# NSA's values by groups of four heads, and FOX's evictions one slot later

## The diff under test

In NSA the units are ordered by group: four heads of one group, "slc" and then "win". The probabilities of a unit go into a ring of 16 and are scaled there by GpSimd with gate over sum. For each step (a group of four units, a block of keys) TensorE transposes the four heads' blocks into one bank ("TA"), ScalarE evicts the high part ("EH"), VectorE the low part ("EL"), and two matmuls of 512 columns ("VA") add to a bank that holds one group's output, values as weights, high and low side by side. The compressed values ("OC") open that bank, with one matmul. At the end ScalarE copies the low half ("OX"), VectorE adds ("OXL"), and the sum is split into `oT_h` and `oT_l` ("OY", "OYL") with no transpose. The gates' tanh becomes an event of its own ("GT"), one slot after the gate's last matmul. In FOX the evictions ("FH", "FL") move from the slot of the transposes to the next; transposes and the broadcast bias take three banks in turn (3, 4, 5), the head's output one (2); some events get a new place within a slot.

```diff
-        return [(k, h, 0, i) for i in range(TT) for h in range(8) for k in ("slc", "win")]
+        return [(k, 4 * g + r, 0, i) for i in range(TT) for g in range(2) for k in ("slc", "win") for r in range(4)]
...
+def group_of(q):
+    kind, h, c, i = units_of(NSA)[4 * q]
+    return kind, h // 4, i, span(units_of(NSA)[4 * q])[1] // P
+
+STEPS = [(q, kb) for q in range(16) for kb in range(group_of(q)[3])]
+ENDS = [n for n, (q, kb) in enumerate(STEPS) if q % 2 and kb == group_of(q)[3] - 1]
+PT_RING = 3
+P_RING = 16
...
-    t_lag, o_lag = {NSA: (2, 3), DIFF: (3, 5), FOX: (3, 5)}[m]
+    t_lag, o_lag = {NSA: (5, 10), DIFF: (3, 5), FOX: (3, 5)}[m]
...
+            if (f + 1) % GATE_STEPS == 0:
+                put(j + 1, "GT", f // GATE_STEPS)
...
-            put(per * i - 12, "SC", i)
-            put(per * i - 10, "CN", i)
-            put(per * i - 8, "TC", i)
-            put(per * i - 6, "OC", i)
+            put(per * i + 3, "SC", i)
+            put(per * i + 5, "CN", i)
+            put(per * i + 7, "TC", i)
+        for q in range(16):
+            kind, g, i, blocks = group_of(q)
+            end = 4 * q + 3
+            put(4 * q + 2, "C", 4 * q + 1)
+            put(4 * q + 4, "C", 4 * q + 3)
+            if kind == "slc":
+                put(end + t_lag + 2, "OC", i, g)
+            for kb in range(blocks):
+                n = STEPS.index((q, kb))
+                put(end + t_lag + kb, "TA", n)
+                put(end + t_lag + 1 + kb, "EH", n)
+                put(end + t_lag + 1 + kb, "EL", n)
+                put(end + t_lag + 3 + kb, "VA", n)
+            if kind == "win":
+                put(end + t_lag + 3 + blocks, "OX", i, g)
+                put(end + t_lag + 3 + blocks, "OXL", i, g)
+                if g == 1:
+                    put(end + t_lag + 4 + blocks, "OY", i)
+                    put(end + t_lag + 4 + blocks, "OYL", i)
...
-            put(q + t_lag + (1 if m == FOX and q % TT == 0 and q else 0), "E", q)
+            if m == FOX:
+                put(q + t_lag + (2 if q % TT == 0 and q else 1), "FH", q)
+                put(q + t_lag + (2 if q % TT == 0 and q else 1), "FL", q)
+            else:
+                put(q + t_lag, "E", q)
...
-            put(TT * h - 2, "FB", h)
+            put(max(0, TT * h - 5), "FB", h)
...
-    order = {k: n for n, k in enumerate(("S", "C", "CN", "TC", "OC", "G", "SC", "FB", "VH", "OH", "OS", "A", "E", "O", "SUQ", "SUB", "SUG", "SUN", "OT", "WL", "W"))}
+    order = {k: n for n, k in enumerate(("GT", "EH", "OX", "OY", "OH", "OS", "FH", "S", "C", "OHL", "OSL", "FL", "EL", "OXL", "OYL","CN", "TC", "OC", "G", "SC", "FB", "VH", "VA", "TA", "A", "E", "O", "SUQ", "SUB", "SUG", "SUN", "OT", "WL", "W"))}
...
+    def plan_f(key):
+        nonlocal turn
+        plan(key, 3 + turn % 3)
         turn += 1
...
-                plan_t(("A", m, e[1]))
+                (plan_f if m == FOX else plan_t)(("A", m, e[1]))
...
-                plan(("FB", e[1]), 2 + e[1] % 2)
+                plan_f(("FB", e[1]))
             elif e[0] == "VH":
-                plan(("OH", e[1]), 2 + e[1] % 2)
-            elif e[0] in ("SC", "TC", "OC"):
-                plan((e[0], e[1]), spare)
+                plan(("OH", e[1]), 2)
+            elif e[0] in ("SC", "TC"):
+                plan((e[0], e[1]), 2 if e[1] else spare)
+            elif e[0] == "OC":
+                plan(("ON", e[1], e[2]), 2 + e[2])
+            elif e[0] == "TA":
+                plan_t(("TA", e[1]))
...
# ScalarE
+                    elif what == "EH":
+                        b = place[("TA", j)][0]
+                        full(act, ("TA", j))
+                        if j >= PT_RING:
+                            step_read(act, j - PT_RING)
+                        nc.scalar.activation(ptn_h[j % PT_RING][:, :], ps[b][:, :], ACT.Copy).then_inc(ptn_hi, 1)
+                    elif what == "OX":
+                        full(act, ("ON", j, e[2]))
+                        if j or e[2]:
+                            free(act, ("ON", j - 1 + e[2], 1 - e[2]))
+                        nc.scalar.activation(otmp_n[:, :], bank(("ON", j, e[2]))[64:128, :], ACT.Copy).then_inc(on_low, 1)
...
# VectorE
-                                link(nc.vector.tensor_scalar(coef[:, j:j + 1], rl[:, j:j + 1], gsm[:, i, gi:gi + 1], None, ALU.mult))
+                                nc.vector.tensor_tensor(coef[:, j - 1:j + 1], rl[:, j - 1:j + 1], gsm[:, i, gi - 1:gi + 1], ALU.mult).then_inc(coef_ready, 1)
...
+                    elif what == "EL":
+                        dve.wait_ge(ptn_hi, j + 1)
+                        b = place[("TA", j)][0]
+                        nc.vector.tensor_tensor(ptn_l[j % PT_RING][:, :], ps[b][:, :], ptn_h[j % PT_RING][:, :].bitcast(f32),
+                                                ALU.subtract).then_inc(psum_free[b], 1)
...
-                            nc.vector.scalar_tensor_tensor(dst, ps[b][:, 0:HD], coef[:, j:j + 1], dst, ALU.mult, ALU.add).then_inc(psum_free[b], 1)
...
# GpSimd
+            for j, u in enumerate(units_of(NSA)):
+                p = scores_at(NSA, j, span(u)[1])
+                pool.wait_ge(coef_ready, j // 2 + 1)
+                nc.gpsimd.tensor_scalar(p, p, coef[:, j:j + 1], None, ALU.mult).then_inc(pn_scaled, 1)
...
# TensorE
+                    elif what == "TA":
+                        q, kb = STEPS[j]
+                        if kb == 0:
+                            pe.wait_ge(pn_scaled, 4 * q + 4)
+                        transposes(("TA", j), [prob_n[(4 * q + r) % P_RING][:, kb * P:(kb + 1) * P] for r in range(4)])
+                    elif what == "VA":
+                        q, kb = STEPS[j]
+                        kind, g, i, blocks = group_of(q)
+                        s0 = span(units[4 * q])[0] // P
+                        bk = bank(("ON", i, g))
+                        v = vn_hl[:, s0 + kb, (2 if kind == "win" else 0) + g].rearrange("p r c -> p (r c)")
+                        pe.wait_ge(ptn_hi, j + 1)
+                        nc.tensor.matmul(bk[:, :], v, ptn_h[j % PT_RING][:, :], start=False, stop=False)
+                        free(pe, ("TA", j))
+                        ins = nc.tensor.matmul(bk[:, :], v, ptn_l[j % PT_RING][:, :], start=False, stop=j in ENDS)
```

More of the change, by code:

```diff
@@ L158, in attention_events @@
     for q in range(U):
-        if has_pv(m, q):
+        if m != NSA and has_pv(m, q):
             put(q + 1, "C", q)
             put(q + t_lag, "A", q)
-            put(q + t_lag + (1 if m == FOX and q % TT == 0 and q else 0), "E", q)
+            if m == FOX:
[3 more added lines that the diff above has]
+                put(q + t_lag, "E", q)
             if m != FOX:
@@ L170, in attention_events @@
         put(last + o_lag + 1, "OH", h)
+        put(last + o_lag + 1, "OHL", h)
         if h % 2:
             put(last + o_lag + 2, "OS", h // 2)
-    for i in range(TT if m != FOX else 0):
+            put(last + o_lag + 2, "OSL", h // 2)
+    for i in range(TT if m == DIFF else 0):
         last = per * (i + 1) - 1 + o_lag
@@ L215, in plan_t @@
         plan(key, 4 + turn % 2)
+        turn += 1
+    def plan_f(key):
+        nonlocal turn
+        plan(key, 3 + turn % 3)
         turn += 1
@@ L337, in build @@
         cpe = at("cpe", [P, 2, 16, 2, 32], f32, RM + 4 * KB)
-        pc = at("pc", [P, 2, 2, 4, 32], f32, RM)
-        pcT = at("pcT", [P, 2, P], f32, RM + 2 * KB)
+        pc = at("pc", [P, 2, 4, 2, 32], f32, RM)
+        ptn_home = [RM + 3 * KB, RM + 7 * KB, RA + 88 * KB]
+        ptn_h = [at(f"ptn_h{n}", [P, S], f32r, ptn_home[n]) for n in range(PT_RING)]
+        ptn_l = [at(f"ptn_l{n}", [P, S], f32r, ptn_home[n] + 2 * KB) for n in range(PT_RING)]
+        prob_homes = [RX, RX + 8 * KB, RA + 40 * KB, RA + 92 * KB, RA + 101 * KB]
+        prob_n = [at(f"prob_n{n}", [P, S], f32, prob_homes[n // 4 if n < 12 else n // 2 - 3] + 2 * KB * (n % 4 if n < 12 else n % 2)) for n in range(P_RING)]
+        pcT = at("pcT", [P, S], f32r, RA + 28 * KB)
+        vn_hl = at("vn_hl", [P, TT, 4, 2, HD], f32r, RA + 48 * KB)
+        otmp_n = at("otmp_n", [HD, S], f32, RM + 11 * KB + 512)
+        osum_n = at("osum_n", [P, 2, 4, P], f32, RA + 105 * KB)
         w2_sb = at("w2_sb", [P, 2, HD], f32, RM + 12 * KB)
@@ L540, in bias_of, with step_read @@
             return (distW if kind == "win" else distD)[:, c0:c0 + n], SLOPES8[h if m == NSA else 2 * h + 1]
+        def step_read(eng, n):
+            if n in ENDS:
+                full(eng, ("ON", ENDS.index(n) // 2, ENDS.index(n) % 2))
+            else:
+                eng.wait_ge(step_done, n + 1 - sum(k <= n for k in ENDS))
         def scores_at(m, j, n):
+            if m == NSA:
+                return prob_n[j % P_RING][:, 0:n]
             return prob_f[j % TT][:, 0:n] if m == FOX else prob[:, j % 4, 0:n]
@@ L732, in compression @@
                     nc.scalar.activation(ksq[:, :], bank(("KC",))[0:HD, 0:HD], ACT.Square).then_inc(ksq_ready, 1)
+                    full(act, ("VC",))
```

(100 more changed lines are left out.)

96 lines of the change are left out of this document (40 added, 56 removed).

## What the kernel has to compute

```python
a = rms_norm(h, attn_norm_g)
# one projection a @ w_in gives the columns of three mixers and the merge gates
# A (NSA): 8 heads in 2 groups of 4; keys and values are one per group
p_c = masked_softmax(s_c, dist_c >= 0)                 # 31 compressed blocks
o_c = einsum('bgrtn,bngd->btgrd', p_c, v_cmp)
o_s = einsum('bgrtm,bgtmd->btgrd', p_s, vs)            # selected blocks
o_w = einsum('bgrts,bsgd->btgrd', p_w, vw)             # window of 256
o_a = gc[0] * o_c + gc[1] * o_s + gc[2] * o_w          # gates per token and head
# B (DIFF): 4 heads, difference of two softmaxes, a norm per head
# C (FOX): 8 heads
s = q @ k.T + Fc[:, None] - F[None, :];  p = masked_softmax(s, causal);  o_c = p @ v
merged = sum(sigmoid(mg[n]) * (o[n] @ w_br[n]) for n in (A, B, C))
h = h + merged @ w_o
h = h + conv_ffn(rms_norm(h, ffn_norm_g))
```

## Where the time went without the edit

| what | before |
|---|---|
| median of 3 runs | 1001.97 us (1001.83 to 1002.26) |
| the profiled execution's own time | 1001.37 us |
| its span | 999.5 us |
| TensorE busy | 977.0 us (98%) |
| VectorE / ScalarE / GpSimd busy | 568.5 / 410.9 / 141.4 us |
| granted clock | full in all but the last slice |

### One profiled run, no edit

One profiled execution on the slowest core, in us unless ns is written; L12 is line 12 of the kernel. 1 busy time (PEld: TensorE's weight loads), 2 busy tenths in 40 slices (PEclk: granted clock), 3 DMA queues, 4 the chain that ended last, 5 costly groups with the idle time before them and its releaser, 6 DMA issues.

```text
span 999.5 us, 12861 instructions
## 1 busy us (share of the span) xinstructions
PE 977.0 (98%) x4869; PEld 812.6 (81%) x4869; DVE 568.5 (57%) x1162; ACT 410.9 (41%) x752; POOL 141.4 (14%) x185
## 2 busy tenths in 40 slices
PE   6999999999999999999999999999999999999998
PEld 5778788998888888888777788888888888888887
DVE  5747888863565885646555553575556556522113
ACT  5346555544246554445666433432232232221110
POOL 3000000010002112222434230022111112100000
PEclk9999999999999999999999999999999999999999
DMA  6512110103222211322101234222232223223222
GB/s 232 213 48 79 44 43 2 43 5 114 94 84 85 84 45 62 108 85 85 52 35 42 85 120 161 77 108 84 85 119 92 85 96 115 84 88 124 85 85 85
DMA packets 13693, 86.38 MB, mean 86 GB/s; under 512 B 1472, under 2 KB 1984, under 8 KB 4288
## 3 DMA queue, kind: packets, MB, share of 16 engines
q1 hardware_dynamic: 13632, 85.55, 23.7%
HBM read 83.44 MB, written 2.10 MB: 86 GB/s over the span
## 4 chain that ended last, share of the span: by engine, by line
PE 85%; DVE 8%; ACT 4%; issue 3%; DMA 1%; SPq 0%; DVEq 0%; ACTq 0%
PE ps L1429 22%; PE ps L1431 22%; PE ps L1430 22%; PE ps L1614 7%; PE ps L1457 3%; PE ps L1585 3%; DVE wl L938 2%; DVE prob L1148 1%; PE ps L1569 1%; PE ps L1570 1%; ACT prob_f L804 1%; DVE prob_f L1148 1%; PE ps L1484 1%; DVE pt_l L1170 1%; DMA x<-x 1%
## 5 line engine op out<-in xcount | busy, mean ns | idle before, releaser
L938 DVE TENSOR_TENSOR wl<-raw,wh 128x512 fp32r<-128x512 f32 (+2 forms) x118 | 172.0, 1462 | 130.6 <-ACT wh L644 129.0
L644 ACT ACTIVATE wh<-raw 128x2048 fp32r<-128x2048 f32 (+1 forms) x58 | 109.4, 1886 | 151.0 <-PE ps L1431 132.0
L1429 PE MATMUL ps<-aT_h,wh 128*128 128x512 f32 (+1 forms) x376 | 146.7, 390 | 0.9 <-DVE aT_l L947 0.9
L1430 PE MATMUL ps<-aT_l,wh 128*128 128x512 f32 (+1 forms) x376 | 146.4, 389 | 0.0
L1431 PE MATMUL ps<-aT_h,wl 128*128 128x512 f32 (+1 forms) x376 | 146.3, 389 | 0.0
L1429 PE MATMUL ps<-wh,aT_h 128*128 128x512 f32 x256 | 102.2, 399 | 0.0
L1431 PE MATMUL ps<-wh,aT_l 128*128 128x512 f32 x256 | 100.1, 391 | 0.0
L1430 PE MATMUL ps<-wl,aT_h 128*128 128x512 f32 x256 | 99.8, 390 | 0.0
L1429 PEld LDWEIGHTS ps<-aT_h,wh 128*128 128x128 f32 (+1 forms) x376 | 70.0, 186 | 16.6 <-issue 1.1
L1431 PEld LDWEIGHTS ps<-aT_h,wl 128*128 128x128 f32 (+1 forms) x376 | 70.0, 186 | 15.2
L1430 PEld LDWEIGHTS ps<-aT_l,wh 128*128 128x128 f32 (+1 forms) x376 | 70.0, 186 | 15.1
(11 more groups left out here) (234 smaller groups left out, 1774.2 us busy)
## 6 DMA issues: line engine op xcount, KB each, us to landing
raw<-wblk SPq DMA_DIRECT2D x72, 1024.0 KB, 4.8
x<-x SPq DMA_DIRECT2D x4, 512.0 KB, 5.5
w_sb<-w SPq DMA_DIRECT2D x1, 2048.0 KB, 9.2
hid<-x SPq DMA_DIRECT2D x1, 2048.0 KB, 9.0
out<-outt SPq DMA_DIRECT2D x8, 256.0 KB, 2.1
stage<-consts SPq DMA_DIRECT2D x1, 708.5 KB, 4.7
later<-consts SPq DMA_DIRECT2D x1, 448.0 KB, 5.4
par<-params SPq DMA_DIRECT2D x1, 204.5 KB, 8.6
```

Source lines behind the costliest of these rows:

```text
L644: nc.scalar.activation(wh[b % 2][:, 0:n], raw[b % RING][:, 0:n], ACT.Copy).then_inc(hi_ready, 4)
L938: ins = nc.vector.tensor_tensor(wl[b % RING][:, cols], raw[b % RING][:, cols], wh[b % 2][:, cols].bitcast(f32), ALU.subtract)
L1429: nc.tensor.matmul(dst, a_h, b_h, start=start, stop=False)
L1430: nc.tensor.matmul(dst, a_h, b_l, start=False, stop=False)
```

## Measured

The edit saved 2.4% of the run time.

The changed kernel takes 978.44 us (median of 4 runs, 976.23 to 978.79); the kernel before took 1002.06 us in the same comparison. The ratio is 0.976, with a 95% interval of 0.9743 to 0.9777: 23.6 us faster. The profiled execution took 978.79 us, with a span of 977.0 us against 999.5 us. The granted clock of TensorE (the share of full speed that the chip allows it) differs a little from run to run: the run of 976.23 us had a mean clock of 1.000, the others 0.996 to 0.998, so a difference of 2 to 3 us between small sets can come from the clock.

A forecast was written before the change was run, and what follows sets the result against it. TensorE was taken to bound NSA's stage, unless another engine became the limit. Terms -22 (work), -2.5 (old idle time), +3 (new waits) and -3 (FOX) gave about -24.5 us: 977.5 us, range 969 to 987.

The forecast's parts named there:

- net about -22 us: NSA's stage, TensorE: value products, compressed-value matmuls and output transposes removed, 512-column matmuls (18.7 us) and eight transposes added.
- "most" of 3.0 us of old idle time: NSA's stage: most of the 3.0 us TensorE idled before the value matmuls should go, counted as -2.5 us.
- The price of a value matmul: NSA's value products: estimated at 0.12 us each, 36.5 us for 304, from at most 0.140 us each in their group.
- With ScalarE so full ... I add 3 us of new waits: NSA's stage: ScalarE nearly full and two banks for the transposes, so 3 us of new waits added.
- The 91 us: ScalarE's forecast load in NSA's stage: from some 76 us to about 91 us, in a stage of about 97.
- I count 3 us back: FOX: of waits of 2.5 + 2.0 us that the lagged evictions address, 3 us are gained.
- the waits that the lagged evictions address: FOX: waits of 2.5 + 2.0 us, said to be addressed by lagging the evictions; 3 us counted back.
- The way to the other side: NSA: ScalarE's and VectorE's in-order queues delay TensorE 0.8 us at most of 38 steps, ending at 1005 us; slower 0.05.

## Looking back

### Why the total came out as predicted while both of its halves were mis-sized

The measured change, -23.6 us, is two halves of about the same size. NSA's stage became 11.8 us shorter, from 121.0 to 109.1 us (TensorE does 76 value matmuls of 512 columns in place of 304 of 64), and FOX's 10.9 us, from 79.2 to 68.3 us, by a new order in ScalarE's queue (the gate's tanh, the heads' outputs and the high part's eviction ahead of the slot's exponential) together with a third bank for transposes and bias. With FOX's part alone undone the kernel took 989.45 us, 11.0 us more, and FOX's stretch was back at 79.2 us.

The prediction said 977.5 us in 969 to 987 us, faster with 0.93, and 978.44 us was measured. It named the bound rightly: TensorE sets both stages. But its terms were about -21.5 us for NSA, new waits included, and -3 us for FOX. Two errors of 9.7 and 7.9 us stood against each other: that the total came out is luck, and no evidence for the sum.

**NSA, "net about -22 us" of TensorE's work and "most" of 3.0 us of old idle time.** Together this was -24.5 us. With the 38 low evictions on VectorE cut from 512 columns to 2 and TensorE's work unchanged, the stage took 101.5 us with its clock at full, 19.5 us less than before; so the term was too large by up to 5 us, as some waits are left in that run. The price of a value matmul was the first failure: 0.12 us was estimated from a group's busy time of 0.140 us, which holds pipeline tails. Start to start, the timeline of the kernel before shows less:

```profile
218.39 1.00 PE L1585 MATMUL ps<-V,probT 128*128 128x64 f32 x8
219.21 0.48 PE L1614 MATMUL ps<-aT_h,wl 128*128 128x512 f32 x1
219.52 0.39 PE L1614 MATMUL ps<-aT_h,wh 128*128 128x512 f32 x1
```

Eight of them move the next matmul's start by 0.82 us, or, with the matmul behind them counted at 0.23 us, take 0.90 us: 0.10 to 0.11 us each, 31 to 34 us for 304 in place of 36.5 us.

**NSA, "With ScalarE so full ... I add 3 us of new waits".** It was 5.6 us, and the engine was another. The prediction saw ScalarE nearly full (91 of 97 us) and said that VectorE falls. The 91 us is a sum over ScalarE's groups, and by the same sum 94.7 us came out; but the groups' records overlap. As a union ScalarE was busy for 78.8 of 112.8 us (100 to 212.83 us), and VectorE, which fell from 97.9 to 87.7 us, for 78% of the shorter stage. But for 0.7 us, every wait of TensorE ends on VectorE, which has to read the scores and evict the low part one after the other, and in part waits for ScalarE's high part first (7.4 us). With the low evictions cut short the stage was 7.6 us shorter, 5.6 us of it waits, although ScalarE and GpSimd were fuller in the stretches from 125 to 175 us. Whether the shorter hold of the bank or VectorE's lighter load did it, no run parts.

**The clock, no term of the sum.** In the changed kernel's trace TensorE's granted clock falls to half (1.2 in place of 2.4 GHz) twice within NSA's stage, after stretches with gaps in its work. Slices of 5 us (us, busy, clock, DMA share, GB/s), TensorE only, and one of 1 us at the bottom of the first fall:

```profile
125.00:130.00 5.00, 3.46 (x23) 1.00 0.00 0
...
145.00:150.00 5.00, 5.00 (x26) 0.70 0.01 3
150.00:155.00 5.00, 4.58 (x27) 0.96 0.01 2
...
175.00:180.00 5.00, 5.00 (x30) 0.77 0.38 161
180.00:185.00 5.00, 5.00 (x29) 0.89 0.00 0
```
```profile
148.00:149.00 1.00, 1.00 (x4) 0.50 0.00 0
```

Lost by these rows: 5 x (0.30 + 0.04 + 0.23 + 0.11) = 3.4 us. In an execution whose NSA instructions were the same and whose clock held, the stage was 2.1 us shorter (107.04 against 109.11 us), so a part of the slow time fell on waits. The Trainium skill states in "TensorE: Matmul & The Clock Gate", section "A second HAM failure mode: psum-queue depth-cycling", of another kernel that short idles between groups of matmuls made the clock swing between its two levels (1.2 and 2.4 GHz) and so cost throughput. The trace agrees here, with 2.1 us; but FOX's stage before had gaps too (22.52 us busy of 25) and kept its full clock in the trace.

So NSA: -19.5 us of work and old idle time, +5.6 us of waits, +2.1 us of clock, which makes -11.8 us.

**FOX, "I count 3 us back" of 2.5 + 2.0 us.** The step that failed is the choice of the view. The two waits, of the head's value matmuls for the high part (2.5 us) and of the transposes for a bank (2.0 us), were those of the matmul records. A matmul record runs on in the pipeline (390 ns for one that is followed by the next after 223 ns), so it covers the first part of every gap: six waits of weight loads for a bank of scores, the longest 0.9 us, show as three of the matmuls, the longest 0.7 us. The weight loads of the same stage waited 13.1 us, 7.1 us of it for scaled probabilities, for scores' banks and for the bias's eviction, the rest with no releaser named. All of that went, and the stage lost 10.9 us. With the new slots and order but without the third bank, weight loads still waited 6.1 us and FOX's stretch lost 6.2 us. The Trainium skill states a rule that bears on this in "Perfetto Trace Analysis", section "Identifying the Most-Contended Engine": matmul busy time is no good measure of how near TensorE is to its limit, since matmuls are pipelined, and the share of weight loads is one. The trace agrees: 22.52 us busy of 25 before and 25.00 after, but 122 and 147 matmuls, 17.95 and 21.60 us of weight loads.

**FOX, "the waits that the lagged evictions address".** The mechanism was named wrongly too. With the evictions back in the slot of their transposes, and the rest of the change in place, the kernel took 978.92 us against 978.44 us: the lag, evictions one slot later, is worth nothing. With the lag kept and the order within the slot as before it took 996.76 us. The order in ScalarE's queue is what counts. The low part's eviction, which frees the bank, keeps its place in VectorE's queue under both orders, but needs the high part first; and a high part behind the slot's exponential waits for this slot's scores, which its own transposes have nothing to do with. ScalarE's idle time before FOX's exponentials shows the knot undone, before and after:

```profile
ACT prob_f L804 <- DVE nmx L1148: 26.6, 23, 2.1
```
```profile
ACT prob_f L867 <- DVE nmx L1232: 8.1, 16, 0.7
```

With the old order and the lag it was 34.5 us, with the new order and no lag 5.8 us. The third bank alone gave 0.3 us at equal clock (986.90 to 986.60 us, one run each), and with the order 4.7 us of FOX's stretch (73.0 to 68.3 us).

What stays open: on ScalarE the order moves the tanh of the gates, the heads' outputs and the high part's eviction together, and no run parted them; nor did one put the new slots of the bias and the tanh back alone.

**The way to the other side**, TensorE waiting 0.8 us at most of 38 steps, with late outputs in bank 2, did not come about: the waits for the low eviction were 3 or 4, the longest 1.1 us, and those for an output's bank 2, the longest 0.8 us.

### What to carry to other kernels

Where TensorE bounds a stage, sum the waits of its weight loads before those of its matmuls, and price a matmul from start to start of its neighbours, not from its group's busy time. Do not judge an engine's load by a sum over groups whose records overlap, nor look for the next wait only on the engine that gets the most new work. In a queue that is worked off in order, put an eviction on which a bank depends ahead of work that waits for this step's own results; here ScalarE stood 10.8 us at such evictions at no cost, while with them behind the exponentials FOX's stretch was over 10 us longer, and the third bank helped only once that order was right. A forecast made of several parts should be tested part by part, as a right total can hide two wrong terms.

### What the runs showed of the hardware

TensorE's granted clock fell to half within stages where TensorE was busy over 90% of the time: NSA's stretches at 22.58 and 24.00 us of 25 had a mean clock of 0.94 and 0.93, and single slices of 5 us 0.70 and 0.77. With the same instructions in NSA and much the same gaps (23.02 and 23.26 us of 25) another execution kept 1.00 throughout that stage, so the fall is not certain in any one run; with the stage 7.6 us shorter and fewer gaps all four runs had a mean clock of 1.000. With FOX's part undone one run at a mean clock of 1.000 took 986.90 us, and three at 0.996 to 0.997 took 989.33 to 989.62 us.
